# The second half of x: transposed by DMA in place of TensorE, norm's weights multiplied in ahead of it

## The diff under test

For tiles 8 to 15, VectorE multiplies the rows' scale and the norm's weights (a new tile `ngB`, one row on all partitions, loaded by a DMA of 512 KB) in one operation, and a DMA transpose of the tile, issued by SyncE, writes `xT`. Their 64 transposes on TensorE and the copies from PSUM by ScalarE and VectorE are gone. Tiles 0 to 7 and the sample tile stay as they were. In SyncE's queue the loads of x 13 to 16 come between the first four transposes, and the loads of `wsT`, `bsB` and `cbB` after the last.

```diff
@@ TensorE
             def gate(s, p):
...
-                if s == 0:
+                if s == 0 and p < 4:
                     pe.wait_ge(act_xt, p + 1)
-                    if p < 6:
-                        pe.wait_ge(dve_xt, p + 1)
+                    pe.wait_ge(dve_xt, p + 1)
+                if s == 0 and p in (4, 5):
+                    for i in range(4):
+                        pe.wait_ge(d_xp[i], 16 * (p - 3))
...
             gate(3, 1)
-            x_transposes(4)
             gate(3, 2)
             gate(3, 3)
             gate(0, 4)
             gate(1, 4)
-            x_transposes(5)
             gate(2, 4)
@@ ScalarE (its x_out(4) and x_out(5) go)
@@ VectorE (its x_out(4) and x_out(5) go)
             def x_apply(t):
                 P = tile_of(t)[1]
                 dve.wait_ge(pool_x, t + 1)
-                if t >= 4:
+                if 4 <= t < 12:
                     dve.wait_ge(pe_xt, t - 3)
...
+                elif t >= 12:
+                    dve.wait_ge(d_xp[t % 4], 16 * (t // 4 - 2))
+                if t in (8, 12):
+                    dve.wait_ge(d_ng, 16)
+                if 8 <= t < 16:
+                    dve.scalar_tensor_tensor(out=xh[:, t % 4, :], in0=xf[:, t % 8, :], scalar=xr[:, t:t + 1], in1=ngB[:],
+                                             op0=ALU.mult, op1=ALU.mult).then_inc(dve_xh, 1)
@@ SyncE
+            def transpose_x(t):
+                col = tile_of(t)[0]
+                sp.wait_ge(dve_xh, t + 1)
+                sp.dma_start_transpose(out=xT[:, :, col:col + 128], in_=xh[:, t % 4, :]).then_inc(d_xp[t % 4], 16)
...
             load_gate(3)
-            for t in range(8, 17):
+            sp.dma_start(out=ngB[:], in_=ngB_d).then_inc(d_ng, 16)
+            for t in range(8, 12):
                 load_x(t)
+            for t in range(8, 12):
+                load_x(t + 4)
+                transpose_x(t)
+            load_x(16)
+            for t in range(12, 16):
+                transpose_x(t)
```

More of the change, by code:

```diff
@@ L94, in build_program @@
     w30B_d = din("w30B", [NS, D])
+    ngB_d = din("ngB", [128, D])
     cw30_d = din("cw30", [120, D])
@@ L166, in build_program @@
         T = at("T", r5, [128, 2, 8, 8, LAGS], BF16)
+        ngB = at("ngB", r5, [128, D], F32)
         Wl = at("Wl", r5 + 12288, [128, 2, NG * LAGS], BF16)
@@ L206, in build_program @@
         d_vec = sem("d_vec")
+        d_ng = sem("d_ng")
+        d_xp = [sem("d_xp%d" % i) for i in range(4)]
         d_ws = sem("d_ws")
@@ L307, in x_transposes @@
                 col, n, t0, nt = PARTS[p]
[L308 to L313, removed]
+                bk = bf16_of(pairs.take(pe, ("xt", p, 0), act_xt, p + 1, dve_xt, p + 1))
+                halves = [bk[:, 0:1024], bk[:, 1024:2048]]
                 if p == 0:
@@ L325, in x_transposes_sample @@
             def x_transposes_sample():
-                bk = bf16_of(pairs.take(pe, "xts", act_xt, 7))
+                bk = bf16_of(pairs.take(pe, "xts", act_xt, 5))
                 pe.wait_ge(dve_xh, 17)
@@ L345, in gate @@
                     pe.wait_ge(dve_wc, s + 1)
-                if s == 0:
+                if s == 0 and p < 4:
                     pe.wait_ge(act_xt, p + 1)
-                    if p < 6:
-                        pe.wait_ge(dve_xt, p + 1)
+                    pe.wait_ge(dve_xt, p + 1)
+                if s == 0 and p in (4, 5):
+                    for i in range(4):
+                        pe.wait_ge(d_xp[i], 16 * (p - 3))
+                if s == 0 and p == 6:
+                    pe.wait_ge(act_xt, 5)
                 feature_major(bk, s, PARTS[p][0], PARTS[p][1]).then_inc(pe_g, 1)
@@ L561, in x_out_sample @@
             def x_out_sample():
-                act.wait_ge(pe_xt, 17)
+                act.wait_ge(pe_xt, 9)
                 bk = bf16_of(pairs.of["xts"])
@@ L697, in _ @@
             gate(3, 1)
-            x_out(4)
             mean_square(13)
@@ L706, in _ @@
             gate(1, 4)
-            x_out(5)
             gate(2, 4)
@@ L748, in x_apply @@
                 dve.wait_ge(pool_x, t + 1)
-                if t >= 4:
+                if 4 <= t < 12:
                     dve.wait_ge(pe_xt, t - 3)
-                dve.tensor_scalar(out=xh[0:P, t % 4, :], in0=xf[0:P, t % 8, :], scalar1=xr[0:P, t:t + 1], scalar2=None,
-                                  op0=ALU.mult).then_inc(dve_xh, 1)
+                elif t >= 12:
[5 more added lines that the diff above has]
+                                             op0=ALU.mult, op1=ALU.mult).then_inc(dve_xh, 1)
+                else:
+                    dve.tensor_scalar(out=xh[0:P, t % 4, :], in0=xf[0:P, t % 8, :], scalar1=xr[0:P, t:t + 1],
+                                      scalar2=None, op0=ALU.mult).then_inc(dve_xh, 1)
             def weight_cast(s):
@@ L763, in x_out @@
                     dve.wait_ge(d_vec, 16)
-                bk = bf16_of(pairs.of["xt", p, 0])[:, 1024:2048] if nt == 2 else bf16_of(pairs.of["xt", p, 1])
+                bk = bf16_of(pairs.of["xt", p, 0])[:, 1024:2048]
                 for k in range(4):
@@ L997, in _ @@
                     x_apply(t)
-                x_out(p)
             x_scale(16)
             x_apply(16)
+            dve.wait_ge(dve_xh, 17)
             conv_matrix(0)
@@ L1359, in _host_layout @@
         "w30B": rows(cw[30], NS),
+        "ngB": rows(inp["norm_g"], 128),
         "cw30": np.ascontiguousarray(np.tile(cw[0:30], (4, 1))),
```

## What the kernel has to compute

```python
def _rmsnorm(x, g):
    xf = x.astype(jnp.float32)
    y = xf * lax.rsqrt(jnp.mean(xf * xf, axis=-1, keepdims=True) + EPS)
    return (y * g.astype(jnp.float32)).astype(x.dtype)

def _layer(x, conv_buf, ...):
    h = _rmsnorm(x, norm_g)                     # tokens x 1024
    z = h @ w_in                                # tokens x 6144
    a_val, a_gl, a_gate, b_u, b_v, b_gate = jnp.split(z, ...)
    # A: GLU -> causal depthwise conv (31 taps) -> LayerNorm -> silu, times silu(a_gate)
    # B: LayerNorm of b_v, a masked 128x128 matrix per head and chunk, times b_u and silu(b_gate)
    y = x + jnp.concatenate([a_out, b_out], axis=-1) @ w_out     # then a final RMSNorm
```

## Baseline

| what | value |
|---|---|
| time, median of 3 runs | 563.47 us (563.12 to 565.01) |
| profiled execution | 564.89 us, span 563.3 us on its slowest core (core 4) |
| PE busy | 531.9 us (94% of the span) |
| DVE, ACT, POOL busy | 304.7, 170.0, 92.7 us |
| chain that ended last | PE 82%, DVE 5%, DMA 4%, issue 3%, ACT 3%, POOL 1% |
| DMA, mean | 110 GB/s |

### One profiled run, no edit

How to read it: one execution, slowest core, us unless ns; L and a number is a source line. 1 busy time by engine, 2 the same in 40 slices (tenths; PEclk the granted TensorE clock), 3 DMA queues, 4 the chain that set the end, 5 groups by cost and what they waited for, 6 DMA issues and landing times.

```text
span 563.3 us, 8854 instructions; the slowest of 8 cores (553.8 to 563.3 us)
## 1 busy us (share of the span) xinstructions
PE 531.9 (94%) x3173; PEld 292.9 (52%) x3173; DVE 304.7 (54%) x636; ACT 170.0 (30%) x251; POOL 92.7 (16%) x121
## 2 busy tenths in 40 slices
PE   8789999997999999999999799999889999999993
PEld 3579545665766677555444244454344444444441
DVE  2353422225746669766789977876455333333332
ACT  3467732111111111162442015677511011111111
POOL 1113140043044142121123000110000000000000
PEclk9799999998999999999999799999979999999998
DMA  8995707035773370611005338999920444344431
GB/s 239 324 325 148 112 4 147 2 66 86 161 117 43 62 115 2 119 39 36 33 15 112 73 63 163 149 160 119 93 38 0 166 159 157 122 128 143 155 141 75
DMA packets 48958, 62.10 MB, mean 110 GB/s; under 512 B 35531, under 2 KB 35771, under 8 KB 48371
## 3 DMA queue, kind: packets, MB, share of 16 engines
q1 hardware_dynamic: 43139, 45.25, 31.3%
q0 software_dynamic: 5632, 16.25, 19.6%
q10 hardware_dynamic: 144, 0.03, 0.0%
HBM read 60.16 MB, written 11.13 MB: 127 GB/s over the span
## 4 chain that ended last, share of the span: by engine, by line
PE 82%; DVE 5%; DMA 4%; issue 3%; ACT 3%; POOL 1%; DVEq 0%; POOLq 0%; ACTq 0%; SPq 0%
PE pp L337 24%; PE pp L470 21%; PE pp L375 19%; PE pp L408 10%; PE pp L391 4%; DMA s_yt<-s_Y 2%; DMA s_XT<-s_X 2%; PE pp L303 2%; ACT s_sl L645 2%; PE pp L321 1%; PE pp L378 1%; DVE s_Y L854 1%; DVE s_ug L865 1%; PE pp L433 1%; POOL s_sml L1086 1%
## 5 line engine op out<-in xcount | busy, mean ns | idle before, releaser
L337 PE MATMUL pp<-s_xT,s_ring 128*128 128x512 bf16 (+2 forms) x1088 | 183.0, 326 | 6.1 <-ACT s_xT L557 1.9
L337 PEld LDWEIGHTS pp<-s_xT,s_ring 128*128 128x128 bf16 x1088 | 94.4, 99 | 91.2 <-issue 18.2
L375 PE MATMUL pp<-s_ring,s_xT 128*128 128x512 bf16 x384 | 85.3, 380 | 0.0
L375 PEld LDWEIGHTS pp<-s_ring,s_xT 128*128 128x128 bf16 x384 | 54.7, 145 | 27.0 <-issue 1.6
L470 PE MATMUL pp<-s_WO,s_mixB 128*128 128x512 bf16 (+1 forms) x272 | 64.3, 379 | 0.9 <-DVE s_mixB L895 0.9
L470 PE MATMUL pp<-s_WO,s_mixA 128*128 128x512 bf16 (+1 forms) x272 | 64.3, 379 | 0.0
L787 DVE SCALAR_TENSOR_TENSOR s_X<-s_th,pp 128x256 bf16<-128x256 f32 x64 | 23.9, 416 | 56.9 <-ACT s_th L583 56.8
L583 ACT ACTIVATE s_th<-pp 128x512 f32<-128x512 f32 x32 | 19.1, 598 | 110.2 <-PE pp L375 110.2
L661 ACT ACTIVATE s_yjunk<-s_yb 128x1024 bf16<-128x1024 f32 (+1 forms) x17 | 18.0, 1056 | 101.4 <-DVE s_yb L947 101.4
L470 PEld LDWEIGHTS pp<-s_WO,s_mixB 128*128 128x128 bf16 (+1 forms) x272 | 26.4, 97 | 33.3 <-issue 1.3
L634 ACT ACTIVATE s_sgb<-pp 128x512 f32<-128x512 f32 (+1 forms) x40 | 19.8, 510 | 78.6 <-PE pp L337 74.3
(11 more groups left out here) (100 smaller groups left out, 498.4 us busy)
## 6 DMA issues: line engine op xcount, KB each, us to landing
s_xf<-x SPq DMA_DIRECT2D x16, 512.0 KB, 15.1
s_ring<-w_in POOLq DMA_DIRECT2D x16, 512.0 KB, 7.3
s_yb<-x SPq DMA_DIRECT2D x16, 512.0 KB, 4.2
y<-s_yb SPq DMA_DIRECT2D x16, 512.0 KB, 2.9
s_wst<-w_in SPq DMA_DIRECT2D x4, 1024.0 KB, 17.6
s_WO<-w_out POOLq DMA_DIRECT2D x8, 512.0 KB, 8.5
s_vW<-w_in POOLq DMA_DIRECT2D x4, 512.0 KB, 9.5
s_st<-st SPq DMA_DIRECT2D x4, 480.0 KB, 4.4
```

What stands on the lines that cost most here:

```text
L337: ins = pe.matmul(out=bk[:, j * 512:j * 512 + n], lhsT=ring[:, s, k, j * 128:(j + 1) * 128], rhs=xT[:, k, col:col + n], start=(k == 0), st ...
L375: ins = pe.matmul(out=bk[:, j * 512:(j + 1) * 512], lhsT=xT[:, k, 2 * u + j:SEQ:PH], rhs=w, start=(k == 0), stop=(k == 7))
```

## Expected

TensorE, working without a gap between 44 and 100 us, was taken to set the end. Transposes removed (-3.6 us), waiting for DMA (+5.6) and a clock dip (+1) gave +3.0 us, 566.5 us, range 561.5 to 571.5.

## Measured

The kernel now needs 3.2% more time.

The changed kernel took 583.86 us (median of 4 runs, 578.19 to 588.42) beside 564.24 us for the kernel before on the same chip: a ratio of 1.0321, 95% interval 1.0222 to 1.0421. Every ratio here compares only the executions that were not in the chip's slower state, three of each kernel in this case and the profiled one of the changed kernel not among them, so it is not the quotient of the two medians, which take in all. The profiled execution is the longest of the four, 588.42 us; the spans of its cores lie between 565.7 and 586.9 us, where those of before lay between 553.8 and 563.3. Its spans are 572.7 us on average over the cores, against 571.9 in the other three, so on the whole it is an ordinary one.

The account below looks back on a forecast made before the run.

Parts of the forecast that it names:

- landing falls near 62, so TensorE would stand 5 to 6 us: Ahead of part 4: the fourth DMA transpose, taking 7.1 us to land, would make TensorE wait; +5.6 us in the sum.
- The loads of x between the transposes: In SyncE's queue: loads of x stand between the four transposes issued in a row, the fourth starting at 54 to 55.5 us.
- The issue times: SyncE's queue: transposes begun near 47 us, each tile holding the queue some 2.4 us, fourth issue at 54 to 55.5 us.
- The clock: TensorE behind the gap: the granted clock would dip after the wait, estimated at +1 us.
- What the blocks of transposes were worth: On TensorE's path: two blocks of 32 transposes removed, 1.8 us each, so -3.6 us.
- TensorE wanted part 4: Gates of part 4: begun near 58.5 us before the change, they would now be wanted at 56.7 us.
- Part 5: Should be ready while the four gates of part 4 run, 14 us, so no wait was counted.
- The longer VectorE operation: Part 4's last tile would leave VectorE near 52.2 us in place of 51.7; VectorE's later work has slack.
- The way to the other side: Transposes overlap in the DMA engines, fourth lands by 58 us, stall 1.3 us, time 561.2 us; faster by over 0.3%: 0.2.
- The sum: Whole kernel: -3.6 + 5.6 + 1 = +3.0 us, 566.5 us; slower by over 0.3% given 0.58.

Follow-up runs that it names:

- the multiplication alone: Against the kernel before: VectorE multiplies in norm's weights for tiles 8 to 15, TensorE keeps the transposes, copies from PSUM are plain; 561.79 us, ratio 0.9989.

## Afterwards

### Why the prediction was wrong

**The main cause.** The direction was right and the size was not: 566.5 us were forecast, with 571.5 as the upper bound, and 583.86 were measured. Part 4, the gates of tiles 8 to 11, now waits for the fourth DMA transpose, and that shares the DMA engines with loads of the convolution's weights and taps that GpSimd issues at 52 us. TensorE stood 13 to 29 us there, by core. With only those loads moved behind the transposes the kernel took 568.0 us and TensorE stood 3.4 to 5.2 us; with the loads of x also moved ahead of the transposes it took 565.33 us, beside 566.95 for the kernel before on that chip, and TensorE stood 0.2 to 0.4 us on all but one core, 1.1 there.

**The step that failed: "landing falls near 62, so TensorE would stand 5 to 6 us".** The prediction named the shared engines and, of GpSimd's loads, the weights but not the taps (43% of the bytes), and priced them by the median landing time of the kernel's other transposes, 7.1 us, as if that were a property of a transpose. In the same trace those took 3.0 to 15.0 us, which the median hid. On the slowest core the fourth tile took 24.2 us, and TensorE stood 23.0 us there. A transpose's time followed its share of the engines: alone a tile landed in 3.1 us; beside GpSimd's loads, in the kernel with all loads of x moved ahead, the transposes had 17% of the engines' time and turned about one tile in 11 us. The Trainium skill, DMA: Bandwidth & Descriptors, section Queues, rings and completion order, says that each engine takes turns between queues by the packet. The trace doesn't show such turns one for one: it has 1073 packets of 256 bytes beside 528 of some 3 KB in those 11 us, and where a packet in the page's sense ends it does not tell. That by such turns a stream of small packets loses to one of large packets is argued from these counts, not tested.

**The loads of x between the transposes.** The prediction counted them (tiles 13 to 15, between the first four transposes) as issue time only. They are the smaller part of the cause: with them alone moved ahead the kernel took 574.75 us and TensorE stood 11 to 13 us, with neither gap of over 20 us left. What remained when GpSimd's loads alone were moved, 3.4 to 5.2 us, also went when these moved too. The waits of 23.0 and 29.4 us, on two cores, were gone when either group of loads was moved, and a share of the engines does not explain them alone: between 57 and 68 us these cores' engines moved 106 and 48 GB/s in all, the other six cores' 178 to 223. Why two cores fell so low stays open.

**The issue times** came out nearly right, in part by luck: the fourth transpose was put at 54 to 55.5 us and was issued at 55.8 on the slowest core. Its tile left VectorE at 53.95 us and not near 52.2, because the longer operation delays each tile (one every 2.2 us in place of 1.74) and not only the last, and the first three issues held the queue for 1.2 to 2.5 us where 2.4 were counted for each. What was not foreseen is that the fourth issue then held SyncE's queue for 12.2 us.

**The clock** was an estimate of 1 us. On the slowest core the gates behind the gap took 16.75 us at a granted clock of 0.83, against 13.97 at 1.00 for the same matmuls without a gap: 2.8 us. It is no fixed price: with only GpSimd's loads moved, gaps of 3.5 and 3.4 us were followed by 16.77 us of gates on core 0 and 13.97 on core 6.

**What the blocks of transposes were worth**, 3.6 us, agrees with the sum on the slowest core: 23.0 of waiting, plus 2.8 of clock, minus 3.6 gives 22.2, and the matrix product that follows the gates began 22.6 us later than before.

**Right:** TensorE wanted part 4 at 57.1 us, against 56.7 forecast. Part 5, the gates of tiles 12 to 15, never waited; the gates of part 4 gave its transposes time enough. The longer VectorE operation cost no time that can be measured where TensorE keeps the transposes: the multiplication alone had a ratio of 0.9989 (0.9941 to 1.0036).

**The way to the other side**, a fourth landing by 58 us and 561.2 us in all, had its condition met, nearly, when both groups of loads were moved: part 4 then began at 54.6 to 58.8 us. That came of emptier engines, not of transposes that overlap. Whether the time followed can't be told: 565.33 beside 566.95 us, ratio 0.9985 (0.9937 to 1.0032), holds both this way's 0.996 and no gain. TensorE is some 2.7 us ahead behind the gates, and most of that is no longer in the average span of the cores (555.8 us beside 556.1 on that chip).

**The metric.** The sum was made for one core. The time is that of the slowest of eight, and waits on shared DMA engines differ by core: on the core that waited longest, 29.4 us, more than twice as long as on the one that waited least, 13.2. The longest wait and the slowest core need not fall together: the core with 29.4 us ended at 580.8 us, the one with 23.0 at 586.9.

### What to carry to other kernels

Before work is moved from an engine to a DMA, list what every queue has in flight in that stretch, also loads that are early and harmless where they are, and price the DMA by its share of the engines, not by a landing time read elsewhere. Many small packets (a DMA transpose's are of 256 bytes here) got 17% of the engines' time beside a queue of packets of some 3 KB, so move the bulk loads out of their way, and order the queue so that nothing stands between the transposes that the next stage waits for. When the gain is a few us of a chain and the price is a wait, remember that the time is set by a core on which the wait is long, not by the typical one. And a gain of a few us early in a kernel can be gone again by its end, so measure it there.

### What the runs showed of the hardware

- Two queues did not halve the engines. With the loads of x moved ahead, beside 3 KB packets of GpSimd's queue (89.6% of the engines' time) the transposes got 17.0%; per packet that is 0.30 us against 0.028 us (share times 11 us times 16 engines, by the packets).
- A DMA transpose alone moved 200 to 220 GB/s in its bursts. The Trainium skill, Advanced Engine Details and Errata, section X-Bar Transpose (TRN2), says that such transposes are as fast as regular DMAs and expects 350 to 400 GB/s; the measurement differs, and it decides for 128x1024 tiles of bf16 that are written, as here, in runs of 128 columns.
- The kernel before already shows the like: its transposes of the convolution's output landed in 3.0 us at best, but in up to 17.9 us on one core and at most 6.2 us on another, in the stretch in which the output weights are loaded. Its cores began the output projection between 426.5 and 436.1 us.
